# f32r products for the RG-LRU projections of a hybrid decoder layer, with a ring of 7 and later 13 buffers

## The chip, the cores and the metric

The kernel runs on the 8 cores of one Trainium2 chip. Each core has its own engines: TensorE (PE) for matrix products, VectorE (DVE), ScalarE (ACT), GpSimd (POOL), SyncE (SP) and 16 DMA engines. Each core computes 64 of the 512 tokens and reads nearly all weights itself; the cores exchange nothing. The metric is the device time in microseconds of the slowest core, and the lower the better.

## The reference

One decoder layer, all in float32, with D = 2048 and 512 tokens:

```python
proj = x @ w_in + b_in                       # 2048 -> 6 x 2048
xr, gr, ca, cg, g_rnn, g_conf = split(proj)
xr = causal_dwconv(xr, rnn_conv_w, rnn_conv_b)           # width 4
r = sigmoid(blockwise(xr, w_a) + b_a); i = sigmoid(blockwise(xr, w_x) + b_x)
log_a = -8 * r * softplus(-lam); a = exp(log_a)
h = scan(h * a + sqrt(1 - a * a) * (i * xr))             # over the tokens
y_rnn = (h * gelu(gr)) @ w_rnn_out
c = silu(layer_norm(causal_dwconv(ca * sigmoid(cg))))    # width 31
y_conf = c @ w_conf_out + b_conf_out
x = LN(ALPHA * x + (sigmoid(g_rnn) * y_rnn + sigmoid(g_conf) * y_conf) @ w_mix_out)
x = LN(ALPHA * x + cross_attention(x, mem))              # 4 heads, 256 rows of memory
x = LN(ALPHA * x + peer(x))   # 8 heads choose 16 of 16384 experts per token, rows of peer_u and peer_v
```

## The kernel before

**Data.** A core holds a window of 512 tokens ending with its own 64 (the recurrence runs over the whole window; the first window tokens are masked where they don't exist). Weights come as tiles of 128 x 2048 f32 (1 MB), each used once, in one fixed order (`load_order`), issued by SyncE into a ring of 13 buffers. The load of a tile waits until TensorE is done with the tile that had the buffer before (`tile_used`); SyncE works in order, so a load that waits holds up all loads behind it.

**The mixer** is written out by hand in 16 steps. The first four window tiles (`FIRST`) come ahead, then in step c:

- `xr(c)` (line 438): 16 products of 128 x 128 weights with 512 tokens, added up in one PSUM bank. It multiplies one xr tile with the whole window of x (`x_window`). It is in one piece, ahead of the step's other tiles.
- the tiles of `SLOTS[c]`: window tiles of ca and cg (lines 413 and 417: 64 own tokens and 32 tokens ahead of them, the halo), then square tiles (line 402: 64 own tokens, 4 products of 512 columns) of gr, grnn, gconf, rnn and cfo. gr, grnn, gconf and rnn all add up in PSUM pair 3, one after the other: the first tile of each waits until VectorE has taken the one before out of it (`gr_bias`, `grnn`, `gconf`).
- `lru_gates(c)` (line 449) in the middle of the step's tiles: two products of the step's convolved channels.

**VectorE** goes through the same 16 steps in order. In a step: `lru_first` (line 968, takes the projection out of PSUM and so waits for `xr(c)`), `lru_conv` (line 978, three taps; the one before them, `conv_0`, is ScalarE's line 770), most of the step's conformer taps (`TAP_SLOTS`; two instructions each, lines 997 and 998), `lru_second` (lines 1005 to 1026: the recurrence with its scan, waits for the gates and ScalarE's functions) with up to three taps put in its holes. What a later square tile needs is done at the head of the step (`grnn` at step 9, `gconf` at step 11, before `lru_first`) or behind `lru_conv` (`gr_bias` at step 7, the affine part of the conformer norm at step 12); `conf_out`, which the first cfo tile needs, ends step 12.

**ScalarE** also goes in order: `conv_0`, at steps 2 and 5 the copies into `conf_window` (line 761), and the functions of `lru_second`.

**Behind the mixer** stand w_mix_out, the cross-attention (q, k, v, xo), the expert choice, the dots with rows of peer_u (line 724: f32r products that spread a token's row; line 1318: the dots) and the sums with rows of peer_v (line 741). The expert rows are gathered into the same 13 buffers.

At X, the end of `xr(15)`, SyncE issues the load of `mem` (line 339), since `mem` lies where `x_window` was; the last rnn tiles (`REST`) are issued ahead of it and the mix tiles behind it.

## Time and profile before

| | us |
|---|---|
| median of 3 runs (1215.43 to 1220.92) | 1216.71 |
| profiled execution | 1214.84 |
| its span on the slowest core (core 0) | 1213.0 |
| spans of the eight cores | 1202.7 to 1213.0 |
| TensorE busy with products | 996.7 |
| VectorE busy | 453.6 |
| ScalarE busy | 158.6 |
| read from HBM, per core | 373.94 MB |

The span runs from a core's first to its last instruction. Busy times are sums over the span, so they say nothing of a single stretch; the kernel passes through stages with different limits. In the rows below, L438 is line 438 of the kernel, "out<-in" names the tensors written and read, and "idle before <-" tells what ended an engine's idle time. An f32 product shows as two MATMUL instructions, an f32r product as one. PEld is the loading of weights.

### The profile page before, as it was taken

The numbers are of one execution on the slowest core, as the hardware profiler recorded it, in microseconds if no ns is written. First come the engines' busy times: TensorE is split into PE (matmuls) and PEld (weight loads), VectorE is DVE, ScalarE is ACT, GpSimd is POOL, SyncE is SP. The second block draws the span as 40 slices with busy tenths as digits, with TensorE's granted clock in tenths as the row PEclk, the third lists the DMA queues.
The fourth block names the chain that finished last, engine by engine and source line by source line (L and its number), as shares of the span: only waits on it lengthen the run. The fifth ranks groups of instructions, "written<-read, shape, count | busy, mean of one in ns | idle before, by whom it ended". The sixth has DMA issues, their size and how long they took to land.

```text
span 1213.0 us, 10225 instructions; the slowest of 8 cores (1202.7 to 1213.0 us)
## 1 busy us (share of the span) xinstructions
PE 996.7 (82%) x4168; PEld 377.4 (31%) x4168; DVE 453.6 (37%) x831; ACT 158.6 (13%) x217; POOL 124.4 (10%) x144
## 2 busy tenths in 40 slices
PE   4999999998999999988868997744697678666665
PEld 0333322433333333333313542442243232111111
DVE  0213155567656542231001100259999972000001
ACT  0112122222222322210001100100000000000000
POOL 0000000000000000000000001042233333332310
PEclk9999999998999999989899999877557856999999
DMA  9999887688699998899999999989999999999996
GB/s 303 291 329 319 245 286 236 206 293 285 190 292 346 324 341 276 279 329 347 342 336 345 341 336 347 333 241 344 318 336 342 335 338 343 332 344 340 337 337 220
DMA packets 54846, 376.18 MB, mean 310 GB/s; under 512 B 6392, under 2 KB 7032, under 8 KB 10000
## 3 DMA queue, kind: packets, MB, share of 16 engines
q1 hardware_dynamic: 35040, 238.42, 59.2%
q0 software_dynamic: 18432, 134.23, 32.4%
q10 hardware_dynamic: 1328, 2.88, 1.1%
q8 instruction: 33, 0.54, 0.2%
q14 instruction: 13, 0.11, 0.0%
HBM read 373.94 MB, written 0.52 MB: 309 GB/s over the span
## 4 chain that ended last, share of the span: by engine, by line
PE 48%; DMA 30%; issue 9%; DVE 6%; SPq 4%; another core or an unknown queue 2%; ACT 1%; POOL 0%; DVEq 0%; POOLq 0%
PE psum L438 17%; DMA ring<-d_peer_v,expert_rows 16%; PE psum L402 15%; PE psum L413 4%; DMA ring<-d_peer_u,expert_rows 3%; DMA ring<-d_xo 3%; DMA ring<-d_k 3%; DMA ring<-d_q 3%; DMA ring<-d_mix 2%; PE psum L449 2%; PE psum L620 2%; DVE work L1318 2%; PE psum L417 2%; DMA ring<-d_ca 2%
## 5 line engine op out<-in xcount | busy, mean ns | idle before, releaser
L438 PE MATMUL psum<-x_window,ring 128*128 128x512 f32 x512 | 224.0, 595 | 0.1
L741 PE MATMUL psum<-ring,act_spread 128*64 128x512 f32 x512 | 125.0, 614 | 65.3 <-DMA ring<-d_peer_v,expert_rows 65.3
L724 PE MATMUL psum<-x_rows,pick_row 128*128 128x512 f32 x256 | 127.0, 612 | 32.9 <-DVE work L1318 32.7
L1318 DVE SCALAR_TENSOR_TENSOR work<-ring,psum 128x1024 f32<-128x1024 f32 x128 | 147.4, 1218 | 9.5 <-DMA ring<-d_peer_u,expert_rows 8.2
L438 PEld LDWEIGHTS psum<-x_window,ring 128*128 128x128 f32 x512 | 96.0, 190 | 126.0 <-issue 125.4
L402 PE MATMUL psum<-ring,work 128*64 128x512 f32 x384 | 92.9, 623 | 25.3 <-DMA ring<-d_xo 10.6
L1157 DVE SCALAR_TENSOR_TENSOR residual<-residual,psum 128x1024 f32<-128x1024 f32 x3 | 3.7, 1222 | 246.2 <-PE psum L741 195.4
L402 PE MATMUL psum<-ring,x_window 128*64 128x512 f32 x384 | 87.8, 609 | 4.4 <-DVE work L1090 4.4
L724 PEld LDWEIGHTS psum<-x_rows,pick_row 128*128 128x128 f32 x256 | 54.7, 265 | 104.0 <-DVE work L1318 103.5
L413 PE MATMUL psum<-ring,x_window 128*64 128x512 f32 x256 | 71.7, 639 | 17.4 <-DMA ring<-d_cg 16.1
L741 PEld LDWEIGHTS psum<-ring,act_spread 128*64 128x64 f32 x512 | 32.4, 138 | 158.5 <-DMA ring<-d_peer_v,expert_rows 108.9
L390 POOL DMA_INDIRECT ring<-d_peer_u,expert_rows x64 | 60.1, 939 | 176.6 <-DVE work L1318 102.4
L371 POOL MEMSET act_spread<- 128x4096 f32 x1 | 3.5, 3512 | 727.9 <-DVE work L1034 727.9
L390 POOL DMA_INDIRECT ring<-d_peer_v,expert_rows x64 | 59.9, 936 | 136.3 <-PE psum L741 105.9
L968 DVE SCALAR_TENSOR_TENSOR lru_padded<-psum,vec,mask 128x512 f32<-128x512 f32 x16 | 12.0, 751 | 161.1 <-PE psum L438 151.3
L402 PEld LDWEIGHTS psum<-ring,work 128*64 128x64 f32 x384 | 27.4, 142 | 86.3 <-issue 41.5
L402 PEld LDWEIGHTS psum<-ring,x_window 128*64 128x64 f32 x384 | 26.9, 140 | 61.4 <-issue 51.1
L997 DVE TENSOR_TENSOR conv<-conf_window,vec 128x512 f32<-128x512 f32 x62 | 42.7, 689 | 1.3
L978 DVE SCALAR_TENSOR_TENSOR lru_conv<-lru_padded,vec,lru_conv 128x512 f32<-128x512 f32 x48 | 36.1, 752 | 16.6 <-ACT lru_conv L770 15.4
L998 DVE TENSOR_TENSOR conv<-conv 128x512 f32<-128x512 f32 x60 | 41.5, 692 | 2.1
L770 ACT ACTIVATE lru_conv<-lru_padded,vec 128x512 f32<-128x512 f32 x16 | 13.0, 813 | 223.8 <-DVE lru_padded L968 223.8
L417 PE MATMUL psum<-ring,x_window 128*32 128x256 f32 x512 | 42.0, 401 | 0.0
(207 smaller groups left out, 724.8 us busy)
## 6 DMA issues: line engine op xcount, KB each, us to landing
ring<-d_cg SPq DMA_DIRECT2D x16, 1024.0 KB, 23.1
ring<-d_xr SPq DMA_DIRECT2D x16, 1024.0 KB, 19.4
ring<-d_ca SPq DMA_DIRECT2D x16, 1024.0 KB, 21.1
ring<-d_gr SPq DMA_DIRECT2D x16, 1024.0 KB, 15.4
ring<-d_grnn SPq DMA_DIRECT2D x16, 1024.0 KB, 12.4
ring<-d_gconf SPq DMA_DIRECT2D x16, 1024.0 KB, 19.3
ring<-d_rnn SPq DMA_DIRECT2D x16, 1024.0 KB, 19.2
ring<-d_cfo SPq DMA_DIRECT2D x16, 1024.0 KB, 17.5
```

The lines of the kernel that those rows point to most:

```text
L390: pool.indirect_dma_start(ring[g % SLOTS_ALL][:, :], None, dram["peer_u" if g < OWN else "peer_v"], bass.IndirectOffsetOnAxis(ap=rows[:, t ...
L402: ins = pe.matmul(psum[k * OWN:(k + 1) * OWN, 2 * p + b, :], lhs_k, tile(t)[:, k * w + b * BANK:k * w + (b + 1) * BANK], start=first, stop ...
L413: pe.matmul(win_own[t[0][:2]][b * OWN:(b + 1) * OWN, :], xown(k), tile(t)[:, r * HALF + b * BANK:r * HALF + (b + 1) * BANK], start=k == 0, ...
L417: ins = pe.matmul(win_halo[t[0][:2]][b * HALO:(b + 1) * HALO, :], x[:, (k + 1) * SEQ - WIN:(k + 1) * SEQ - OWN], tile(t)[:, r * HALF + b * ...
L438: ins = pe.matmul(xr_bank, tile(("xr", c))[:, k * P:(k + 1) * P], x[:, k * SEQ:(k + 1) * SEQ], start=k == 0, stop=k == KC - 1)
L449: ins = pe.matmul(psum[:, 2 + j, :], gw[:, start:start + P], xc[:, :], start=True, stop=True)
L724: ins = pe.matmul(psum[:, 2 + 2 * (i % 3) + b, :], pick[:, t * QUAD:(t + PARTS) * QUAD], x_rows[:, k * HALF + b * BANK:k * HALF + (b + 1) ...
L741: ins = pe.matmul(psum[k * OWN:(k + 1) * OWN, b, :], spread[:, n * OWN:(n + 1) * OWN], ring[g % SLOTS_ALL][:, k * HALF + b * BANK:k * HALF ...
L978: dve.scalar_tensor_tensor(xc[:, :], xp[:, k:k + SEQ], col("rnn_w", k * KC + c), xc[:, :], ALU.mult, ALU.add).then_inc(V.sem, V.mark(f"con ...
L997: own(dve.tensor_tensor(product, src, weights_of("conf_w", h, k), ALU.mult), f"tap{h}_{k}")
L998: own(dve.tensor_tensor(acc, acc, product if k else weights_of("conf_b", h), ALU.add), f"conv_add{h}_{k}")
L1318: dve.scalar_tensor_tensor(junk[k][:, :], ring[t % SLOTS_ALL][:, k * HALF:(k + 1) * HALF], 1.0, pair(1 + i % 3), ALU.mult, ALU.mult, accum ...
```

## The change

- The projection `xr` and the gate products are computed from split operands. ScalarE copies an operand to f32r (`hi`), VectorE subtracts that from the f32 value (`lo`), and TensorE adds up three f32r products (hi x hi, hi x lo, lo x hi) in place of one f32 product. Split are: x once at the start (`x_hi`, `x_lo`, four pieces of 2048 columns), the weights of every step in two halves (`w_his`, `w_los`, done one step ahead, behind the short convolution), the gate weights (`gw_hi`, `gw_lo`) and the convolved channels (`xc_hi`, `xc_lo`).
- x and the xr tiles now come through the ring; an own copy of the last 96 tokens (`x96`) is loaded ahead of all.
- The two copies of x take room, so the ring has 7 buffers; 6 more lie where x_hi and x_lo were and are used from `REST[0]` (rnn 12) on. Their first loads wait for the end of `xr(15)` (`xr_half` at 32).
- `xr(c)` is cut in four pieces. In all steps but 0 and 5, the first piece stands ahead of the step's tiles and each other piece ahead of tiles 1, 2 and 3; the gates stand ahead of tile 6 or, in shorter steps, behind the last one. In steps 0 and 5 the four pieces stand together.
- The window tiles' own part is cut in 32-column pieces with a tile position, as the halo part already was. `FIRST` has six tiles instead of four.
- The slots are dealt out anew (5 to 7 square tiles a step from step 3 on), window 0 is gated in step 1, window 1 in step 3, `gr_bias` comes at step 5, `grnn` at step 8, and the conformer taps go to steps 2 to 10. `gr_bias` and the affine part of the conformer norm now stand behind the weights' split on VectorE.

```diff
-SLOTS_ALL = 13
+RING, MORE = 7, 6
+SLOTS_ALL = RING + MORE
...
-    slots = [window0[4:10], window0[10:], gr[:4] + window1[:3], window1[3:10], window1[10:] + gr[4:5], gr[5:12], gr[12:],
-             grnn[:7], grnn[7:], gconf[:HK], gconf[HK:], early[:6], early[6:11], early[11:] + cfo[:4], cfo[4:10], cfo[10:]]
-    return window0[:4], slots, late
+    slots = [window0[6:], gr[:3] + window1[:8], window1[8:], gr[3:9], gr[9:],
+             grnn[:6], grnn[6:11], grnn[11:], gconf[:6], gconf[6:11], gconf[11:], early[:6], early[6:11],
+             early[11:] + cfo[:5], cfo[5:11], cfo[11:]]
+    return window0[:6], slots, late
...
-    order = []
-    for q, t in enumerate(FIRST):
+    order = FIRST[:2]
+    for q, t in enumerate(FIRST[2:]):
         order += [("xw", q), t]
     order += [("xr", 0)]
     for c, tiles in enumerate(SLOTS):
         for i, t in enumerate(tiles):
             order.append(t)
-            if i == len(tiles) // 2 and c + 1 < KC:
+            if i == 1 and c + 1 < KC:
                 order.append(("xr", c + 1))
...
         xp = sb("lru_padded", [P, RNN_K - 1 + SEQ], ctx=actx)
         la, ix, av, tv, sq = (sb(f"lru_{n}", [P, SEQ], ctx=actx) for n in ("la", "ix", "a", "tanh", "root"))
-        gw = sb("lru_gates", [P, 2 * GATES], ctx=actx)
+        gw = sb("lru_gates", [P, GATES], ctx=actx)
+        gw_hi, gw_lo = (sb(f"lru_gates_{n}", [P, 2 * P], F32R, actx) for n in ("hi", "lo"))
+        xc_hi, xc_lo = (sb(f"lru_conv_{n}", [P, SEQ], F32R, actx) for n in ("hi", "lo"))
...
         cstat = sb("conf_stats", [P, 4 * OWN], ctx=actx)
-        x = sb("x_window", [P, KC * SEQ], ctx=actx)
+        x96 = sb("x_window", [P, KC * WIN], ctx=actx)
+        w_hi = [sb(f"w_hi{i}", [P, HALF], F32R, actx) for i in range(2)]
+        w_lo = [sb(f"w_lo{i}", [P, HALF], F32R, actx) for i in range(2)]
+        x_hi = sb("x_hi", [P, KC * SEQ], F32R, actx)
+        x_lo = sb("x_lo", [P, KC * SEQ], F32R, actx)
         actx.close()
...
                 def load(t):
-                    if t[0] == "xw":
-                        sp.dma_start(x[:, t[1] * D:(t[1] + 1) * D], dram["xw"][t[1]]).then_inc(x_in[t[1]], 16)
-                        return
-                    if before[t] is not None:
-                        sp.wait_ge(tile_used.sem, tile_used.at(before[t]))
+                    old = before[t]
+
+                    if old is None:
+                        if place[t] >= RING:
+                            sp.wait_ge(xr_half, 2 * KC)
+                    elif old[0] == "xw":
+                        sp.wait_ge(x_lo_made, old[1] + 1)
+                    elif old[0] == "xr":
+                        sp.wait_ge(w_lo_made, 2 * old[1] + 2)
+                    else:
+                        sp.wait_ge(tile_used.sem, tile_used.at(old))
                     n = dram[t[0]].shape[-1]
                     sp.dma_start(tile(t)[:, 0:n], dram[t[0]][t[1]]).then_inc(loaded[place[t]], 16)
...
+                        load_row(sp, "b_ca0", gfm)
                     if t == ("xr", 0):
...
-                                      start=k == 0, stop=k == KC - 1)
+                            for g in range(OWN // HALO):
+                                to, own = b * OWN + g * HALO, x96[:, k * WIN + (1 + g) * HALO:k * WIN + (2 + g) * HALO]
+                                pe.matmul(win_own[t[0][:2]][to:to + HALO, :], own,
+                                          tile(t)[:, r * HALF + b * BANK:r * HALF + (b + 1) * BANK],
+                                          start=k == 0, stop=k == KC - 1, tile_position=(0, to))
                         for b in range(P // HALO):
                             ins = pe.matmul(win_halo[t[0][:2]][b * HALO:(b + 1) * HALO, :],
...
-                def xr(c):
-
-                    in_ring(pe, ("xr", c))
+                def xr(c, part):
+
+                    s, k0 = part // 2, part % 2 * HK // 2
+                    pe.wait_ge(x_lo_made, part + 1)
                     if c:
                         pe.wait_ge(V.sem, V.at(f"xp{c - 1}"))
-                    for k in range(KC):
-                        ins = pe.matmul(xr_bank, tile(("xr", c))[:, k * P:(k + 1) * P], x[:, k * SEQ:(k + 1) * SEQ],
-                                        start=k == 0, stop=k == KC - 1)
-                    ins.then_inc(tile_used.sem, tile_used.mark(("xr", c)))
+                    pe.wait_ge(w_lo_made, 2 * c + s + 1)
+                    for k in range(k0, k0 + HK // 2):
+                        kk = s * HK + k
+                        wh, wl = w_hi[s][:, k * P:(k + 1) * P], w_lo[s][:, k * P:(k + 1) * P]
+                        xh, xl = x_hi[:, kk * SEQ:(kk + 1) * SEQ], x_lo[:, kk * SEQ:(kk + 1) * SEQ]
+                        pe.matmul(xr_bank, wh, xh, start=kk == 0, stop=False)
+                        pe.matmul(xr_bank, wh, xl, start=False, stop=False)
+                        ins = pe.matmul(xr_bank, wl, xh, start=False, stop=kk == KC - 1)
+                    if part % 2:
+                        ins.then_inc(xr_half, 1)
 
                 def lru_gates(c):
-                    pe.wait_ge(gw_in[c // GATE_PAIR % 2], 16 * (c // GATE_PAIR // 2 + 1))
-                    pe.wait_ge(V.sem, V.at(f"conv{c}_{RNN_K - 1}"))
+                    pe.wait_ge(V.sem, V.at(f"gw_lo{c}"))
+                    pe.wait_ge(V.sem, V.at(f"xc_lo{c}"))
                     if c:
                         pe.wait_ge(A.sem, A.at(f"thi{c - 1}"))
                     for j in range(2):
-                        start = (c % (2 * GATE_PAIR)) * 2 * P + j * P
-                        ins = pe.matmul(psum[:, 2 + j, :], gw[:, start:start + P], xc[:, :], start=True, stop=True)
+                        wh, wl = gw_hi[:, j * P:(j + 1) * P], gw_lo[:, j * P:(j + 1) * P]
+                        pe.matmul(psum[:, 2 + j, :], wh, xc_hi[:, :], start=True, stop=False)
+                        pe.matmul(psum[:, 2 + j, :], wh, xc_lo[:, :], start=False, stop=False)
+                        ins = pe.matmul(psum[:, 2 + j, :], wl, xc_hi[:, :], start=False, stop=True)
                     ins.then_inc(E.sem, E.mark(f"gates{c}"))
...
-                for q, t in enumerate(FIRST):
-                    pe.wait_ge(x_in[q], 16)
+                pe.wait_ge(x96_in, 16)
+                for t in FIRST:
                     window_tile(t)
                 for c in range(KC):
-                    xr(c)
-                    if c == 2:
-                        pe.wait_ge(const_in, 16)
-                        window_transposes(0)
+                    between = 0 if c in (0, 5) else 3
+                    for part in range(4 - between):
+                        xr(c, part)
                     if c == 5:
-                        window_transposes(1)
-                    if c == 7:
                         pe.wait_ge(A.sem, A.at("gr_tm"))
                         pe.wait_ge(V.sem, V.at("gr_tm"))
                         transposes("gr", xres, 3)
-                    if c == 12:
-                        conf_stat(1)
                     for i, t in enumerate(SLOTS[c]):
-                        if i == (len(SLOTS[c]) + 1) // 2:
+                        if between and 1 <= i <= between:
+                            xr(c, i)
+                        if i == between:
+                            if c == 3:
+                                window_transposes(1)
+                            if c == 12:
+                                conf_stat(1)
+                        if i == between + 3:
                             lru_gates(c)
...
@@ -496,7 +524,10 @@
                         if n in ("cg0", "ca0", "ca1"):
                             window_tile(t)
                         elif n == "cg1":
-                            pe.wait_ge(A.sem, A.at("cwin0_1"))
+                            if k == 0:
+                                pe.wait_ge(const_in, 16)
...
                                 taken = "gr_bias" if n == "grnn" else "grnn"
                                 pe.wait_ge(V.sem, V.at(taken))
                             square_tile(3, xown(k), t, k == 0, k == KC - 1)
+                    if len(SLOTS[c]) <= between + 3:
+                        lru_gates(c)
...
 
             @block.scalar
             def _(act):
+                def w_his(c, s):
+                    in_ring(act, ("xr", c))
+                    if c:
+
+                        act.wait_ge(xr_half, 2 * c + s - 1)
...
                                        src.rearrange("p (j b t) -> p b j t", b=P // n, t=n),
                                        ACT.Copy, scale=0.5).then_inc(A.sem, A.mark(f"cwin{k}_{i}"))
 
+                def gates_hi(c):
+                    act.wait_ge(gw_in, 16 * (c // GATE_PAIR + 1))
+                    if c:
+                        act.wait_ge(E.sem, E.at(f"gates{c - 1}"))
+                    start = c % GATE_PAIR * 2 * P
+                    act.activation(gw_hi[:, :], gw[:, start:start + 2 * P], ACT.Copy).then_inc(A.sem, A.mark(f"gw_hi{c}"))
+
+                def load_gates(c):
...
                         act.wait_ge(V.sem, V.at(f"ix{c - 1}"))
                     act.activation(xc[:, :], xp[:, 0:SEQ], ACT.Identity, scale=col("rnn_w", c),
                                    bias=col("rnn_b", c)).then_inc(A.sem, A.mark(f"conv{c}_0"))
+                    gates_hi(c)
+                    act.wait_ge(V.sem, V.at(f"conv{c}_3"))
+                    act.activation(xc_hi[:, :], xc[:, :], ACT.Copy).then_inc(A.sem, A.mark(f"xc_hi{c}"))
...
+                for q in range(4):
+                    in_ring(act, ("xw", q))
+                    act.activation(x_hi[:, q * D:(q + 1) * D], tile(("xw", q))[:, :], ACT.Copy).then_inc(x_hi_made, 1)
+                for s in range(2):
+                    w_his(0, s)
+
...
-                        window_tanh(c // 5)
-                    if c == 7:
+                    if c in (1, 3):
+                        window_tanh(c // 2)
+                    if c == 5:
                         act.wait_ge(tile_used.sem, tile_used.at(("gr", KC - 1)))
                         first_bank("gr_tm", xres, 3)
-                    if c == 8:
...
-                    if c in (2, 5):
-                        window_in(c // 5)
-                    if c == 2:
+                    if c in (1, 3):
+                        window_in(c // 2)
+                    if c == 1:
...
+                        load_row(act, "b_ca1", gfm)
+                    if c + 1 < KC:
+                        w_his(c + 1, 0)
...
+                def w_los(c, s):
+                    dve.wait_ge(w_hi_made, 2 * c + s + 1)
+                    dve.tensor_tensor(w_lo[s][:, :], tile(("xr", c))[:, s * HALF:(s + 1) * HALF],
+                                      w_hi[s][:, :].bitcast(F32), ALU.subtract).then_inc(w_lo_made, 1)
+
...
+                    dve.wait_ge(xr_half, 2 * c + 2)
                     if c:
...
+                    dve.wait_ge(A.sem, A.at(f"gw_hi{c}"))
+                    dve.tensor_tensor(gw_lo[:, :], gw[:, start:start + 2 * P], gw_hi[:, :].bitcast(F32), ALU.subtract)\
+                       .then_inc(V.sem, V.mark(f"gw_lo{c}"))
+                    dve.wait_ge(A.sem, A.at(f"xc_hi{c}"))
+                    dve.tensor_tensor(xc_lo[:, :], xc[:, :], xc_hi[:, :].bitcast(F32), ALU.subtract)\
+                       .then_inc(V.sem, V.mark(f"xc_lo{c}"))
 
...
+                for q in range(4):
+                    dve.wait_ge(x_hi_made, q + 1)
+                    dve.tensor_tensor(x_lo[:, q * D:(q + 1) * D], tile(("xw", q))[:, :],
+                                      x_hi[:, q * D:(q + 1) * D].bitcast(F32), ALU.subtract).then_inc(x_lo_made, 1)
+                for s in range(2):
+                    w_los(0, s)
 
...
-                        window_gate(c // 5)
-                    if c == 7:
+                    if c in (1, 3):
+                        window_gate(c // 2)
+                    if c == 5:
                         dve.wait_ge(tile_used.sem, tile_used.at(("gr", KC - 1)))
                         second_bank("gr_tm", xres, 3)
-                    if c == 9:
+                    if c == 8:
 
                         dve.wait_ge(tile_used.sem, tile_used.at(("grnn", KC - 1)))
...
-                    if c == 7:
+                    if c + 1 < KC:
+                        w_los(c + 1, 0)
+                        w_los(c + 1, 1)
+                    if c == 5:
 
                         dve.wait_ge(E.sem, E.at("T_gr"))
```

## Rows read from the trace of the kernel before

**Rows 1.** The head of the page.
```profile
span 1213.0 us, 10225 instructions; the slowest of 8 cores (1202.7 to 1213.0 us)
```

**Rows 2.** The chain of waits in order of time, around X: start us, us, what.
```profile
495.21 13.93 PE psum L438 x32
...
541.31 29.64 DMA ring<-d_mix
```

**Rows 3.** Busy time by stretches, core 0; last: granted clock, DMA share, GB/s.
```profile
100.00:500.00 400.00, 395.01 (x1494) 144.68 (x1493) 203.33 (x285) 102.83 (x130) 0.00 (x0) 0.99 0.86 280
540.00:550.00 10.00, 10.00 (x50) 3.79 (x48) 0.00 (x0) 1.02 (x1) 0.00 (x0) 1.00 1.00 351
```

**Rows 4.** Timeline of TensorE, steps 4 and 5: start us, us, engine, line.
```profile
202.07 1.98 PE L449 MATMUL psum<-lru_conv,lru_gates 128*128 128x512 f32 x4
203.98 1.08 PE L413 MATMUL psum<-ring,x_window 128*64 128x512 f32 x4
204.99 0.64 PE L417 MATMUL psum<-ring,x_window 128*32 128x256 f32 x8
...
212.16 14.00 PE L438 MATMUL psum<-x_window,ring 128*128 128x512 f32 x32
...
227.43 7.09 PE L402 MATMUL psum<-ring,x_window 128*64 128x512 f32 x32
```

**Rows 5.** f32r products of the dots stage: tile pick_row (ns min/median/max), timeline.
```profile
L724 PE MATMUL psum<-x_rows,pick_row x256: 388/628/797, 830.5 to 1003.3; 128*128 128x512 f32 x128
...
938.87 0.74 PE L724 MATMUL psum<-x_rows,pick_row 128*128 128x512 f32 x2 [0.41 <-DVE work L1318]
...
938.87 0.30 PEld L724 LDWEIGHTS psum<-x_rows,pick_row 128*128 128x128 f32 x2 [0.84 <-DVE work L1318]
```

**Rows 6.** Timeline of VectorE, step 9, whose projection ended at 346.6 us.
```profile
346.73 0.75 DVE L968 SCALAR_TENSOR_TENSOR lru_padded<-psum,vec,mask 128x512 f32<-128x512 f32 x1 [10.64 <-PE psum L438]
348.44 2.33 DVE L978 SCALAR_TENSOR_TENSOR lru_conv<-lru_padded,vec,lru_conv 128x512 f32<-128x512 f32 x3 [0.96 <-ACT lru_conv L770]
350.68 0.68 DVE L997 TENSOR_TENSOR conv<-conf_window,vec 128x512 f32<-128x512 f32 x1
...
357.94 0.69 DVE L1005 SCALAR_TENSOR_TENSOR lru_la<-lru_la,mask 128x512 f32<-128x512 f32 x1
...
366.08 0.22 DVE L1026 SCALAR_TENSOR_TENSOR h_own<-lru_la,work 128x64 f32<-128x64 f32 x1
```

**Rows 7.** Splits of 1024 elements (groups by line); ScalarE's timeline, projection ended at 117.8.
```profile
L915 ACT ACTIVATE x_hi<-residual 128x1024 fp32r<-128x1024 f32 x1 | 1.0, 1048 | 0.0
L1219 DVE TENSOR_TENSOR x_lo<-residual,x_hi 128x1024 fp32r<-128x1024 f32 x1 | 1.2, 1225 | 0.9 <-ACT x_hi L915 0.9
...
119.92 0.37 ACT L761 ACTIVATE conf_window<-psum 128x256 f32<-128x256 f32 x1
```

**Rows 8.** Timeline of VectorE, step 12, whose projection ended at 433.0 us.
```profile
440.15 1.23 DVE L1100 TENSOR_TENSOR conv<-conv,vec 128x1024 f32<-128x1024 f32 x1
...
449.85 1.22 DVE L1121 SCALAR_TENSOR_TENSOR conv<-conv 128x1024 f32<-128x1024 f32 x1
```

**Rows 9.** Timeline of TensorE, step 7: four tiles behind an idle stretch; that stretch's clock (third from last).
```profile
284.58 9.37 PE L402 MATMUL psum<-ring,x_window 128*64 128x512 f32 x32 [4.39 <-DVE work L1090]
...
284.58:294.00 9.42, 9.42 (x33) 2.87 (x34) 7.18 (x9) 1.06 (x1) 0.00 (x0) 0.75 0.82 237
```

**Rows 10.** Timeline of TensorE, the first projection.
```profile
32.99 14.00 PE L438 MATMUL psum<-x_window,ring 128*128 128x512 f32 x32
```

**Rows 11.** Timeline of SyncE's queue around X.
```profile
484.60 7.54 SPq L318 DMA_DIRECT2D ring<-d_rnn  x4
509.17 0.38 SPq L339 DMA_DIRECT2D mem<-d_mem  x1
...
510.47 31.17 SPq L318 DMA_DIRECT2D ring<-d_mix  x16
```

87 lines of the change are left out of this document (47 added, 40 removed).

## The prediction

> **What bounds the kernel now.** Start with the page's head and the chain of waits in order of time [rows 1, 2]. Of a 1213.0 us span, the mixer (projections, RG-LRU, conformer branch) runs to about 531 us. In its 16 steps the chain is TensorE almost without a break: the projection of step 15 (x32), squares, gates, the next stretch. From 541 us on the chain is made of waits for weight tiles (d_mix here, then d_q, d_k and most of the rest). The view by stretches says the same [rows 3]: from 100 to 500 us TensorE is busy 395.0 of 400 us while the DMA moves 280 GB/s; in 540 to 550 us the DMA moves 351 GB/s. So before 531 us TensorE sets the pace, after it the DMA does. What the change is worth is how much earlier the DMA gets to the tiles behind the mixer. The end of step 15's projection is the point to follow, call it X: 495.21 + 13.93 = 509.1 us [rows 2].
>
> **TensorE's own work.** From the timeline of TensorE [rows 4]: a projection takes 13.9 us (14.00 less the overlap of the last one), 32 instructions of 0.429 us and 0.2 us of starting up; four square tiles take 7.02 us, so 1.72 us each and 0.15 us per group; a gate pair takes 1.91 us (202.07 to 203.98); half a window tile takes 1.01 + 0.57 = 1.58 us, a whole one 3.16 us. The f32 product is two instructions, 0.858 us in all.
>
> What an f32r product of 128x512 costs can be read off the dots stage [rows 5]: two of them take 0.74 us from first start to last end, one alone at least 0.388 us, typically 0.40 there, so 0.34 us lies between the starts; 0.11 us of this is the first weight load (two take 0.30 us, each 0.19). That leaves 0.229 us per product in a stream, each with its own weights. Bounds: 0.34 us (if no load were hidden) and 0.21 us (half of 0.429, were the loads free). I take 0.229: a new load of 0.19 us fits behind it. Projection: 48 x 0.229 = 11.0 us plus 0.2 us for every piece, 2.95 us a piece; saved 13.9 - 11.8 = 2.1 us a step in four pieces, and each of the three squares in between pays 0.15 us of its own. Gates: 6 x 0.229 + 0.2 = 1.57 us, saves 0.34.
>
> Window tiles: the own part is cut in 32-column pieces, as the halo part is already. Between the 64-wide and the 32-wide form the stream breaks (four 64-wide instructions should need 2 x 0.429 = 0.86 us and take 1.01; eight 32-wide ones of 256 columns should need 0.43 us and take 0.57). With one form I expect 2 x (0.86 + 0.43) = 2.6 us a tile. The other end is no gain, 3.16 us: + 0.56 us for each of 26 tiles after the first projection, 15 us.
>
> **What VectorE and ScalarE have to do per step.** Times count from the end of step c's projection. In the timeline of VectorE [rows 6] the evacuation starts 0.15 us behind it and the third tap of the short convolution ends at 4.1 us. Now follow, in this order on VectorE, the splits: ScalarE writes xc_hi (512 elements, about 0.65 us) and the two halves of the next weights (1.05 us each [rows 7]), VectorE subtracts (1.22 us per half [rows 7]). So xc_lo is there at 5.65 us and the second w_lo at 8.5 us, 4.35 us later than VectorE would have been free before. gw_lo hides behind ScalarE. Then the taps, 1.45 us each (350.68 to 357.94 is five of them), and the recurrence, which with three taps in its holes took from 357.94 to 366.30: 8.4 us. With 7 taps VectorE is free at 8.5 + 4 x 1.45 + 8.4 = 22.7 us.
>
> TensorE in a step of five or six tiles: gates can start at 5.65 us, since only two or three squares (3.6 or 5.3 us) stand ahead of them. They end at 7.2; four pieces and three single squares are 4 x 2.95 + 3 x 1.87 = 17.4 us; the next projection ends at 24.6 us. Before, a step of six took 26.4 us. VectorE (22.7) is just inside. So an undisturbed step gains about 2 us, not more.
>
> **Where the alternation meets VectorE.** Before, the 13.9 us projection stood ahead of each step's tiles and covered VectorE's previous step. Now the first tile comes one piece after it, at 7.2 + 2.95 = 10.2 us. In four places that tile waits for something VectorE does only after the splits and taps:
> - Step 8: gconf 0 needs the PSUM bank taken out ("grnn"), which stands behind all of step 7 on VectorE: 22.7, r_first 0.7, 1.2 for the copy: 24.7 us instead of 10.2. 14.5 us of idle TensorE. Step 7 to 8: 24.7 + 3 x 1.87 + 3 x 2.95 = 39.2 us.
> - Step 11: rnn 0 needs "gconf" behind step 10 (five taps): 21.2 us instead of 10.2; the step takes 35.7 us.
> - Step 13: cfo 0 needs "conf_out". Before, that ended 9.7 us after the affine part, which ended 4.3 us after the convolution (8.4 us after the projection) [rows 8]; with the splits' 4.35 us ahead of it the affine part ends at 12.7, conf_out at 22.4, against 15.0: 7.4 us; the step takes 22.4 + 2 x 1.87 + 2 x 2.95 = 32.1 us.
> - Step 5: the projection is one lump (11.2 us, from 9.1 to 20.3 after step 4's), gr_tm waits for step 4's eight taps (24.15 + 0.7), the transposes wait for it 4.5 us; grnn 0 needs gr_bias, which now stands behind the splits: 24.85 + 4.1 + 4.35 + 1.2 = 34.6 us, a wait of 8 us where before it was 4.39 [rows 9]. Steps 4 to 6: 64.2 us.
> A fifth, smaller: in step 1 the first cg1 tile waits for ScalarE's copies into conf_window, which came right behind conv_0 (done 2.5 us after the projection [rows 7]) and now stand behind conv_3 and xc_hi: 5.9 us, no squares left to cover it; 4.4 us idle.
>
> **Start.** Before, the first projection started at 32.99 us [rows 10], when nine tiles of 1 MB had come (3.4 us each). Now 11 tiles, x96 and two rows of biases stand ahead, 3.5 tiles more: 33.0 + 3.5 x 3.4 = 44.9 us. Then the split of the weights' first half, 2.3 us, and 11.2 us of products in one group: the projection of step 0 ends at 58.4 us instead of 46.9. Two more window tiles are done by then.
>
> **The sum for X.** Ends of the projections. Step 0: 58.4. Ten window tiles and gates (26 + 1.9) and step 1's pieces among squares (17.4): 103.7. Then 5.9 of waiting, eight window tiles and gates (22.7), step 2's pieces among window tiles (20.05): step 2 at 152.3. Five window tiles and gates (14.9), 17.4: step 3 at 184.6 (VectorE, with ten taps and the gating of the second window, is ready at about 184.4, just in time). In step 3 ScalarE's two copies into conf_window push the first w_lo to 8.15: + 8.15 + 17.4: step 4 at 210.2. + 64.2: step 6 at 274.4. Then 24.6, 39.2, 24.6, 24.6, 35.7, 24.6, 32.1, 24.6, 24.6 for steps 7 to 15: 529.0 us. Before it was 509.1: 19.9 us late.
>
> Price of the clock: after the 4.39 us of idling four tiles took 9.37 us instead of 7.02, 2.35 us more [rows 9]; the granted clock over them is 0.75, so it stood at the lower of its two levels for half the time [rows 9]. Six waits of 4.4 us and more: 6 x 2.35 = 14.1 us.
>
> Behind X: before, SyncE issued rnn 12 to 15 at 484.6 us, ahead of X, and at X the load of mem and then the mix tiles [rows 11]. Now rnn 12 goes to the first of the six new buffers and so waits for X itself. Four tiles more stand between X and the first DMA-bound tile: 4 x 1.049 MB at 351 GB/s [rows 3], 3.0 us each, 12.0 us. From there on everything is behind the DMA and moves as a whole. The smaller ring costs little by itself: a step loads six or seven tiles, 7 x 3.0 = 21 us and some 2 us until a load lands, against 24.6 us; were it the bound, 1 us a step or 7 us in all.
>
> Profiled execution: 1214.84 us (1.8 above its span) + 19.9 + 14.1 + 12.0 = 1260.8 us. The median shown is 1.9 us above the profiled execution: 1263 us.
>
> **A rule against the change.** From 100 to 500 us the slowest core is 99% busy at a granted clock of 0.99, the upper of the two levels [rows 3]. So the sum has no term for a clock that falls under load. The Trainium skill, "TensorE: Matmul & The Clock Gate", Part 1, says that three cores of a die running dense matmuls bring the die to 13/16 of the clock. No stretch here shows that; with it, 410 us of TensorE work (below) would be 23% longer.
>
> **Rivals.**
> - *Faster, 1188 us, 0.13.* VectorE's order does not hold the first tiles up (the evacuations at steps 8 and 11 come early enough). It decides at 10.2 us behind each projection: if VectorE is there, TensorE runs its own work only. From 58.4: 26 window tiles (68 us), 74 squares (127), 15 projections of 11.0 (165), 15 gate pairs (21), transposes 5, starting up of pieces and groups 24: 410 us, X at 468 us; 1214.8 - 41 + 12 = 1186, at the median 1188. For it: the work removed is real. Against it: 22.7 us of VectorE rows.
> - *Half hidden, 1231 us, 0.08.* The six waits are 50 us together; if VectorE comes to half of them in time, 25 us of waiting and 7 us of low clock go: 1263 - 32.
> - *The ring starves (+ 7 us), or the window tiles gain nothing (+ 15 us):* inside the forecast's range, as is a product of 0.21 us (- 7).
> - *The clock falls under the f32r streams, 1340 us, 0.04.* The four tiles of [rows 9] took 1.33 times as long with part of them at the lower level. 410 us x 0.33 = 135 us, of which the waits hide some 50. Against it: the full clock in [rows 3].
>
> **Numbers.** Forecast 0.75, its own range 1240 to 1285 us. To leave out no more than 2 in 10: 1212 to 1285. Less than 0.5% (6 us) a measurement of this kernel can't tell from no change. Slower: 0.75 + 0.04 + 0.05 of the half-hidden case = 0.84; same 0.03; faster 0.13.
>
> **What would show it.** Right: TensorE idle some 14 us at gconf 0, 11 at rnn 0, 8 at cfo 0 and before grnn 0, released by VectorE; products 0.23 us apart; windows of 2.6 us; step 15's projection ending between 520 and 550 us; d_rnn 12 issued at its end. Wrong: those tiles find their banks free, or the projection's end comes before 500 us.

## The result, and the profile after

| | median | lowest to highest | runs |
|---|---|---|---|
| before | 1216.5 us | 1214.28 to 1308.73 | 10 |
| changed | 1266.38 us | 1258.09 to 1320.9 | 10 |

The ratio is 1.0406, interval [1.036, 1.0452]: the change costs 4.1%, where 1263 us had been forecast. The profiled execution of the changed kernel took 1258.99 us. In some executions a pair of cores is held at a granted clock of 0.8125 for a while; so the experiments are compared by core 0 and by the ratio to the kernel before that ran beside them.

The head of the page, its busy times and its slices, changed kernel:

```profile
span 1257.2 us, 11537 instructions; the slowest of 8 cores (1249.2 to 1257.2 us)
...
PE 975.9 (78%) x4712; PEld 445.3 (35%) x4712; DVE 517.3 (41%) x899; ACT 211.9 (17%) x285; POOL 124.5 (10%) x144
...
PE   4798999699598797976776899783599887666665
...
DVE  1342187847668464440200110048999974000001
```

The span grew by 44.2 us against [rows 1]. Each slice is 31 us. In the kernel before, TensorE's row stood at 8 or 9 from slice 2 to slice 17; here it dips to 7, 6 and 5. The waits of TensorE up to 560 us, changed kernel, core 6 (engine, line, the releaser, us in total, times, the longest):

```profile
PE psum L430 <- DMA ring<-d_cg: 26.5, 7, 9.5
PE psum L417 <- DVE work L1161: 14.0, 1, 14.0
PE psum L473 <- DVE lru_conv_lo L1058: 12.6, 9, 2.0
PE psum L417 <- DVE work L1165: 8.9, 1, 8.9
PE psum L417 <- DVE work L1180: 7.2, 1, 7.2
PE psum L417 <- DVE conv L1212: 7.1, 1, 7.1
PE psum L430 <- ACT conf_window L804: 4.2, 1, 4.2
PE psum L445 <- DVE residual L1114: 3.4, 1, 3.4
```

Before, this list had a single wait for VectorE inside the mixer, the 4.39 us of [rows 9]. Now L1161 is the copy "grnn" ahead of gconf 0 (step 8), L1165 the "gconf" copy ahead of rnn 0 (step 11), L1180 gr_bias ahead of grnn 0 (step 5), L1212 conf_out ahead of cfo 0 (step 13), L804 the conf_window copies (step 1), L1114 the gr residual (step 5), and L1058 the xc_lo that the gates want, nine times. The first row is mostly the wait for the first weights, as before.

The longest of them as TensorE's timeline shows it, step 8 (start us, us, instruction, idle before it):

```profile
309.98 0.39 PE L462 MATMUL psum<-x_hi,w_lo 128*128 128x512 f32 x1
310.30 3.65 PE L417 MATMUL psum<-ring,x_window 128*64 128x512 f32 x16
315.94 0.47 PE L473 MATMUL psum<-lru_conv_hi,lru_gates_hi 128*128 128x512 f32 x1 [1.98 <-DVE lru_conv_lo L1058]
...
317.77 0.39 PE L461 MATMUL psum<-x_lo,w_hi 128*128 128x512 f32 x1
318.00 0.40 PE L462 MATMUL psum<-x_hi,w_lo 128*128 128x512 f32 x1
...
320.08 0.39 PE L462 MATMUL psum<-x_hi,w_lo 128*128 128x512 f32 x1
334.43 3.68 PE L417 MATMUL psum<-ring,x_window 128*64 128x512 f32 x8 [13.97 <-DVE work L1161]
...
341.34 1.94 PE L417 MATMUL psum<-ring,x_window 128*64 128x512 f32 x8
```

And what VectorE does meanwhile, the same kernel:

```profile
310.41 0.75 DVE L1041 SCALAR_TENSOR_TENSOR lru_padded<-psum,vec,mask 128x512 f32<-128x512 f32 x1 [3.95 <-PE psum L462]
...
315.14 0.69 DVE L1058 TENSOR_TENSOR lru_conv_lo<-lru_conv,lru_conv_hi 128x512 fp32r<-128x512 f32 x1 [0.36 <-ACT lru_conv_hi L828]
316.09 2.36 DVE L1013 TENSOR_TENSOR w_lo<-ring,w_hi 128x1024 fp32r<-128x1024 f32 x2 [0.26 <-ACT w_hi L789]
...
332.32 0.19 DVE L1103 COPY h_own<-lru_la 128x64 f32<-128x64 f32 x1
332.55 0.69 DVE L1202 SCALAR_TENSOR_TENSOR h_own<-h_own,work 128x512 f32<-128x512 f32 x1
333.16 1.22 DVE L1161 TENSOR_TENSOR work<-psum,residual 128x1024 f32<-128x1024 f32 x1
```

TensorE has one piece done at 320.5 us, and VectorE works almost without a gap from the splits to L1161 (13.37 of the 13.90 us of the wait). The tile behind the piece needs the last instruction of that list. Its 3.68 us instead of 1.94 are the clock, as the stretches of core 6 show (third from last: the granted clock; last: GB/s):

```profile
100.00:500.00 400.00, 340.98 (x1720) 179.12 (x1722) 234.47 (x319) 128.96 (x169) 0.00 (x0) 0.93 0.76 251
320.50:334.40 13.90, 0.00 (x0) 0.00 (x0) 13.37 (x20) 3.86 (x5) 0.00 (x0) 0.67 0.93 315
334.40:351.20 16.80, 16.77 (x62) 8.73 (x64) 0.05 (x1) 0.00 (x0) 0.00 (x0) 0.87 0.37 130
351.20:375.80 24.60, 24.34 (x104) 12.77 (x104) 19.89 (x28) 11.02 (x14) 0.00 (x0) 1.00 0.71 208
```

Where [rows 3] had TensorE busy 395 of 400 us at a clock of 0.99, it is now busy 341 us at 0.93. X, the end of step 15's projection, moved from 509.1 us on core 0 to 546.2 us on core 6, 37.1 of the 44.2 us. In the mean of the eight cores it moved from 509.2 to 543.7 us, by 34.5 us, and the span by 44.7 us.

SyncE's queue around X, core 6:

```profile
546.28 3.07 SPq L341 DMA_DIRECT2D ring<-d_rnn  x4
549.39 0.49 SPq L357 DMA_DIRECT2D mem<-d_mem  x1
...
550.95 39.12 SPq L341 DMA_DIRECT2D ring<-d_mix  x16
```

The last four rnn tiles are issued at X and not 25 us ahead of it [rows 11]; the mix tiles follow.

### The profile page after: what moved, and what is told of

It is laid out like the page before. It is cut to its first block, busy times and chain, and to the rows that moved or that the text cites. A ratio compares the mean times of both kernels' runs of the same rounds, so it can differ in the third digit from the quotient of the medians.

```text
span 1257.2 us, 11537 instructions; the slowest of 8 cores (1249.2 to 1257.2 us)
## 1 busy us (share of the span) xinstructions
PE 975.9 (78%) x4712; PEld 445.3 (35%) x4712; DVE 517.3 (41%) x899; ACT 211.9 (17%) x285; POOL 124.5 (10%) x144
## 4 chain that ended last, share of the span: by engine, by line
DMA 40%; PE 33%; DVE 14%; issue 9%; ACT 2%; SPq 1%; DVEq 0%; POOL 0%; ACTq 0%; POOLq 0%
DMA ring<-d_peer_v,expert_rows 15%; PE psum L417 9%; DMA ring<-d_peer_u,expert_rows 5%; DMA ring<-d_mix 5%; PE psum L460 4%; PE psum L461 3%; PE psum L462 3%; DMA ring<-d_k 3%; DMA ring<-d_q 3%; DMA ring<-d_xo 2%; DMA ring<-d_cg 2%; PE psum L430 2%; PE psum L655 2%; DVE lru_conv L1051 2%; DVE work L1409 2%
## 5 line engine op out<-in xcount | busy, mean ns | idle before, releaser
L759 PE MATMUL psum<-x_rows,pick_row 128*128 128x512 f32 x256 | 141.4, 681 | 23.6 <-DVE work L1409 23.5
L460 PE MATMUL psum<-x_hi,w_hi 128*128 128x512 f32 x256 | 108.9, 425 | 3.4 <-DVE w_lo L1013 3.4
L417 PE MATMUL psum<-ring,x_window 128*64 128x512 f32 x384 | 94.2, 625 | 22.0 <-DVE work L1161 14.0
L461 PE MATMUL psum<-x_lo,w_hi 128*128 128x512 f32 x256 | 102.7, 401 | 0.0
L462 PE MATMUL psum<-x_hi,w_lo 128*128 128x512 f32 x256 | 101.6, 397 | 0.0
L759 PEld LDWEIGHTS psum<-x_rows,pick_row 128*128 128x128 f32 x256 | 61.7, 299 | 102.2 <-DVE work L1409 101.7
L430 PE MATMUL psum<-ring,x_window 128*32 128x512 f32 x512 | 72.5, 639 | 31.3 <-DMA ring<-d_cg 26.5
L460 PEld LDWEIGHTS psum<-x_hi,w_hi 128*128 128x128 f32 x256 | 49.4, 193 | 53.4 <-issue 44.0
L462 PEld LDWEIGHTS psum<-x_hi,w_lo 128*128 128x128 f32 x256 | 49.2, 192 | 11.7
L461 PEld LDWEIGHTS psum<-x_lo,w_hi 128*128 128x128 f32 x256 | 49.7, 194 | 8.7
## 6 DMA issues: line engine op xcount, KB each, us to landing
ring<-d_rnn SPq DMA_DIRECT2D x16, 1024.0 KB, 12.6
```

The costliest lines, as they stand in the source:

```text
L417: ins = pe.matmul(psum[k * OWN:(k + 1) * OWN, 2 * p + b, :], lhs_k, tile(t)[:, k * w + b * BANK:k * w + (b + 1) * BANK], start=first, stop ...
L430: pe.matmul(win_own[t[0][:2]][to:to + HALO, :], own, tile(t)[:, r * HALF + b * BANK:r * HALF + (b + 1) * BANK], start=k == 0, stop=k == KC ...
L460: pe.matmul(xr_bank, wh, xh, start=kk == 0, stop=False)
L461: pe.matmul(xr_bank, wh, xl, start=False, stop=False)
L462: ins = pe.matmul(xr_bank, wl, xh, start=False, stop=kk == KC - 1)
L759: ins = pe.matmul(psum[:, 2 + 2 * (i % 3) + b, :], pick[:, t * QUAD:(t + PARTS) * QUAD], x_rows[:, k * HALF + b * BANK:k * HALF + (b + 1) ...
```

## Experiments

The theory T: the products got cheaper as worked out, and what makes the kernel slower is the alternation alone, since it takes away the projection that stood between VectorE's previous step and the tile that needs it; a smaller part is the last four rnn tiles loaded behind X. Its first rival: the alternation is harmless, and the splits (their work on VectorE, their later start, the smaller ring) cost the time. Its second: no wait matters much, and the clock does it.

| run | median | before, run beside it | ratio, interval | X, core 0 | of it at 0.8125 | span, core 0 |
|---|---|---|---|---|---|---|
| changed, as above | 1266.38 | 1216.5 | 1.0406 [1.036, 1.0452] | 544.7 | 0 | 1255.4 |
| r1_after (changed, again) | 1268.33 | 1215.87 | 1.0397 [1.0288, 1.0505] | 544.0 | 0 | 1259.2 |
| r0_before (before, one execution) | 1221.1 | 1215.87 | none | 509.0 | 0 | 1213.3 |
| e1_lumps | 1236.61 | 1266.83 | none | 490.5 | 105 | 1203.7 |
| e8_lumps_again | 1251.47 | 1294.02 | none | 478.8 | 0 | 1193.6 |
| e10_lumps_third | 1202.07 | 1216.91 | 0.9798 [0.9764, 0.9832] | 475.6 | 0 | 1185.8 |
| e2_three_lumps | 1261.0 | 1266.83 | none | 525.3 | 60 | 1239.6 |
| e3_late_rnn | 1279.23 | 1266.83 | 1.0099 [1.007, 1.0129] | 546.7 | 45 | 1249.9 |
| e4_alternate | 1296.8 | 1266.83 | 1.0239 [1.0209, 1.0269] | 574.9 | 57 | 1277.5 |
| e7_alternate_mild | 1309.22 | 1294.02 | none | 557.0 | 42 | 1262.4 |
| e5_window_form | 1203.72 | 1215.87 | 0.9885 [0.9795, 0.9976] | 499.3 | 0 | 1200.7 |
| e6_lumps_and_order | 1196.99 | 1215.87 | 0.9784 [0.9678, 0.989] | 473.1 | 0 | 1179.4 |
| e9_lumps_and_order_again | 1245.6 | 1294.02 | none | 478.6 | 15 | 1185.6 |

X and the spans are those of the profiled execution. "Of it at 0.8125" is how many us ahead of X core 0 spent at that clock; each costs a busy TensorE up to 0.19 us. All experiments but e10_lumps_third ran on one chip, in three groups some minutes apart; the kernel before took 1267, 1216 and 1294 us beside them.

**The alternation taken out (e1_lumps, e8_lumps_again, e10_lumps_third: one program).**

```diff
-                    between = 0 if c in (0, 5) else 3
+                    between = 0
```

The places of the gates, of window 1's transposes and of the second conformer statistic hang on `between` too: the gates now stand ahead of tile 3 of the step, behind the whole projection.

> The changed kernel with the four pieces of every projection put together again ahead of the step's tiles (as in steps 0 and 5). Theory 'order' (the pieces bring the first tile to TensorE 8 us earlier than before, and VectorE is then still in the step before): the waits at gconf 0, rnn 0 and cfo 0 (14.0, 8.9 and 7.1 us in the changed kernel) shrink to under 3 us each, the restarts between pieces (1 us a step) go, the projection of step 15 ends at 470 to 490 us instead of 546, and the time falls by 60 to 75 us to 1190 to 1205 us, below the kernel before. Theory 'ring' (seven buffers can't cover an 11 us projection, the alternation is what keeps the DMA running): new waits for weight tiles behind each projection, and 1240 us or more.

> The changed kernel with between = 0 in every step, the same program as e1_lumps, on another chip. Theory A (the f32r projection saves about 20 us of TensorE ahead of X and the alternation alone turns it into a loss): X at about 490 us on core 0, 1185 to 1195 us where the kernel before takes 1216, a ratio of 0.974 to 0.983. Theory B (e1_lumps looked fast only because the kernel before was slow on that chip, 1266.8): 1205 to 1217 here, a ratio of 0.99 to 1.00.

> The changed kernel with between = 0 in every step once more, for a ratio to the kernel before on a chip whose cores stay at one clock. Theory A (splitting and ring win about 30 us together on an undisturbed core, as core 0 of e8_lumps_again had it with a span of 1193.6 us against 1213 for the kernel before, and the alternation alone costs some 60 us, 1255.4 on core 0 of the changed kernel): 1188 to 1202 us against 1216, a ratio of 0.977 to 0.988. Theory B (splitting and ring by themselves win nothing that outlives the mixer): 1210 to 1220, a ratio of 0.995 to 1.003.

The medians of the first two, 1237 and 1251 us, missed what was expected (1190 to 1205, 1185 to 1195), and the kernel before itself took 1267 and 1294 us beside them; in their profiled executions core 6 spent 438 and 531 us at the clock of 0.8125. e8_lumps_again ran on the chip of e1_lumps and not, as its expectation says, on another; e10_lumps_third did run on another, and gave the interval: splits, ring, slots and window tiles without the alternation are 2.0% faster than the kernel before. The window tiles' form alone gave 1.2% in the kernel before (e5_window_form below). What the f32r products, the smaller ring and the new slots are worth one by one, no run shows. TensorE's waits of e10_lumps_third up to 560 us, core 0:

```profile
PE psum L430 <- DMA ring<-d_cg: 26.8, 7, 10.1
PE psum L417 <- DMA ring<-d_mix: 15.5, 15, 4.7
PE psum L417 <- DVE work L1180: 8.4, 1, 8.4
PE psum L473 <- DVE lru_conv_lo L1058: 3.3, 10, 0.6
...
PE psum L417 <- DVE work L1161: 2.2, 1, 2.2
...
PE psum L430 <- ACT conf_window L804: 1.0, 1, 1.0
```

The changed kernel's core 0, for comparison:

```profile
PE psum L473 <- DVE lru_conv_lo L1058: 12.6, 9, 2.1
PE psum L417 <- DVE work L1161: 12.5, 1, 12.5
PE psum L417 <- DVE work L1165: 10.4, 1, 10.4
```

L1165 and L1212 are gone, L1161 fell from 12.5 to 2.2, and only gr_bias stayed, since step 5 was a lump already. X comes at 475.6 us, 33.5 ahead of the kernel before. This is near the rival "faster, 1188 us" of the prediction, which put TensorE's own work at X = 468. So T holds and its first rival falls.

The 69.1 us between core 0 of the two kernels can be added up. Waits: gconf 0 10.3, rnn 0 10.4, cfo 0 7.1, gates 9.3, gr residual 2.7, conf_window 3.2, gr_bias -0.5, together 42.5. Low clock behind the four long waits that are new, 2.35 each [rows 9]: 9.4. Streams broken and started again: a step of six tiles takes 24.6 us in the changed kernel and 23.6 here (428.4 to 452.0), 1.0 us in 14 steps: 14. And step 15's first three tiles now stand ahead of X: 5.6. Together 71.5 us, 2.4 more than measured. Read another way, ahead of X TensorE is idle for 85.9 us in the changed kernel and for 44.2 here, and busy for 458.8 and 431.4: 41.7 us of the 69.1 are waiting, and of the 27.4 us of longer busy time 9.2 are the granted clock of 0.5, 5.6 the three tiles, and 12.6 the breaks, 0.9 us a step. The second rival, the clock alone, is thus worth 9 us and not 69.

**Lumps at the three long waits alone (e2_three_lumps).**

```diff
-                    between = 0 if c in (0, 5) else 3
+                    between = 0 if c in (0, 5, 8, 11, 13) else 3
```

> The changed kernel with the pieces put together only in steps 8, 11 and 13, those whose first tiles wait for VectorE. Theory 'order': gconf 0 still waits until VectorE has finished step 7, but the projection lies ahead of it: step 7's projection end to step 9's takes 55 us instead of 65, step 10's to 12's 53 instead of 61, step 12's to 14's 52 instead of 59; with the clock that no longer falls, 1236 to 1246 us. Theory 'ring': no gain or a loss, 1266 us or more.

Core 0: the waits are 5.8 us at gconf 0 (12.5 before the edit), 0.8 at rnn 0 (10.4) and 2.0 at cfo 0 (7.1); that is 21.4 us of waits less. Steps 8 and 9 together take 57.7 us instead of 64.7, steps 11 and 12 take 52.3 instead of 61.9, steps 13 and 14 take 51.9 instead of 59.2: 23.9 us, the waits and a little of the clock. X gains only 19.4 us, as this core spent 60 us ahead of X (136 in all) at 0.8125, about 11 us of time, and the span 15.8. The median of 1261 us lies above the 1236 to 1246 expected; the kernel before took 1267 beside it, and there is no interval. The waits are thus the cost at the places named; the 34.7 us from here to X of e1_lumps, in whose X there are 45 us more at 0.8125, lie in the steps that still alternate.

**The rnn tiles loaded ahead of the ring's new buffers (e3_late_rnn).**

```diff
-MORE_FROM = REST[0]
+MORE_FROM = LATER[0]
```

> The changed kernel with the six late buffers used from mix 0 on instead of rnn 12, so that rnn 12 to 15 go through the ring of seven and don't wait for the end of step 15's projection. Theory 'four tiles behind X': the mix tiles come some 10 us earlier relative to that end, 1254 to 1258 us. Rival (what stands behind the mixer hides it, since the end was only 44 us later where mix 15 was 47.6 us later): 1262 to 1266 us.

SyncE's queue around X, core 0:

```profile
531.50 7.75 SPq L341 DMA_DIRECT2D ring<-d_rnn  x4
546.75 0.38 SPq L357 DMA_DIRECT2D mem<-d_mem  x1
```

The rnn tiles go out 15 us ahead of X, and the transposes behind the mix stage start 71.4 us behind X, against 81.9 in the changed kernel and 70.8 in the kernel before: 10.5 us, as expected. From X to the end of the span it is 703.2 us, against 710.7 and 703.9. One core is not enough for this, though: in the kernel before alone, this last stretch takes 695.4 to 703.9 us on the eight cores. Their means are 72.0, 79.2 and 68.3 us to the transposes, and 704.7, 709.9 and 699.7 us to the end: the edit wins 7.2 us at the mix stage and 5.3 at the end, where its cores spent 45 to 115 us behind X at 0.8125. The median, 1279 us, missed the 1254 to 1258 expected; its ratio of 1.0099 belongs to a group in which the kernel before took 1266.8 us and the changed kernel was not run, so it can't be set beside 1.0406.

**The alternation alone, put into the kernel before (e4_alternate, e7_alternate_mild).** The f32 projection and the ring of 13 stay (the expectation of e7_alternate_mild says 9); the projection is cut in four groups of eight instructions, and the gates move behind tile 5 or the step's last tile, as in the changed kernel.

```diff
-                    for k in range(KC):
+                    for k in range(4 * part, 4 * part + 4):
...
-                    xr(c)
+                    between = 0 if c in (0, 7) else 3
+                    for part in range(4 - between):
+                        xr(c, part)
...
+                        if between and 1 <= i <= between:
+                            xr(c, i)
```

> The kernel before (f32 products, ring of 13, its own slots) with nothing changed but the projection in four pieces that alternate with tiles 1 to 3 of all steps but 0 and 7, and the gates behind tile 5 or the last one as in the changed kernel. Theory 'order': waits of about 5 us at gconf 0, 8 at rnn 0, 3 at cfo 0, 1 us a step for restarts, some 5 us of lower clock: 1245 to 1255 us. Rival 'only with the split' (VectorE without the splits is early enough, the alternation costs its restarts alone): 1228 to 1234 us.

TensorE's waits up to 590 us, core 0 of e4_alternate:

```profile
PE psum L458 <- DVE work L967: 13.9, 2, 7.2
PE psum L402 <- DVE work L1087: 6.1, 1, 6.1
PE psum L402 <- DVE work L1099: 3.9, 1, 3.9
PE psum L402 <- DVE work L1083: 3.4, 1, 3.4
...
PE psum L402 <- DVE conv L1130: 3.0, 1, 3.0
```

X comes 66 us later than in the kernel before; this core spent 57 us ahead of it at 0.8125 (167 in all), which cost some 9 us. The same tiles wait as in the changed kernel, for shorter; there are no splits on VectorE's path. The largest row was in no expectation: in steps 2 and 5 the transposes of the window (L458) stood behind the whole projection and now stand behind one piece of it. So the run was repeated with lumps there:

```diff
-                    between = 0 if c in (0, 7) else 3
+                    between = 0 if c in (0, 2, 5, 7) else 3
```

> The kernel before (f32 projection, ring of 9) with the projection in four pieces that alternate with the step's first tiles in every step but 0, 2, 5 and 7: in steps 2 and 5 the run e4_alternate had put TensorE behind the four products and then behind the window transposes L458 (7.18 and 6.68 us), which these lumps take away. Theory A (the last chunk of a step comes too late for whatever VectorE makes between its pieces, and the cost is the sum of the waits): X moves back by the 13.9 us of the two transposes, and about 20 us of waits are left (gates 2.3, gr residual 1.9, gr_bias 3.9, gconf 0 3.4, rnn 0 6.1, cfo 0 3.0) against 4.4 before, with 2 to 5 us of clock: X 15 to 21 us after the kernel before, of which some 5 are won back behind X: 1226 to 1234 us where the kernel before takes 1216. Theory B (alternating costs nothing by itself, e4_alternate was slow by its two transposes and its chip): within 5 us of the kernel before, 1211 to 1221.

TensorE's waits for others than the DMA up to 570 us, core 0 of e7_alternate_mild:

```profile
PE psum L402 <- DVE work L1087: 7.8, 1, 7.8
PE psum L402 <- DVE work L1099: 4.0, 1, 4.0
PE psum L450 <- issue: 3.3, 3, 2.3
PE psum L402 <- DVE work L1083: 3.2, 1, 3.2
PE psum L402 <- DVE conv L1130: 3.0, 1, 3.0
```

The transposes wait no more. Yet X comes at 557.0 us, 48 behind the kernel before, and not 15 to 21: my expectation counted the waits and little else. With one more of 0.2 us these waits are 16.5 us more than the kernel before has, and the start is 1.9 us later. The granted clock of 0.5 behind them costs 9 us more than there, the 42 us at 0.8125 about 7. The three tiles moved ahead of X are 5.4 us. That leaves about 8 us for the breaks, 0.6 in each of 12 steps; step 15's stretch of six tiles, with no wait in it, takes 27.1 us against 26.5. Theory B (the alternation costs nothing) can't be ruled out by e4_alternate's interval, since it blames that run's transposes. It is ruled out by the waits above, and by core 0's span in all executions: 1256.5 to 1265.1 us here, 1227.7 to 1238.5 us for the kernel before that ran beside it, on which the same core was granted about the same clock (0.87 to 0.90). The ratio of 1.0117 carries no interval, and its slowest core spent 555 us at the reduced clock.

**The window tiles' form alone (e5_window_form), in the kernel before.**

```diff
-                            pe.matmul(win_own[t[0][:2]][b * OWN:(b + 1) * OWN, :], xown(k),
+                            for g in range(OWN // HALO):
+                                to, own = b * OWN + g * HALO, xown(k)[:, g * HALO:(g + 1) * HALO]
+                                pe.matmul(win_own[t[0][:2]][to:to + HALO, :], own,
```

> The kernel before with the own part of the window tiles in 32-column pieces and nothing else. Theory 'TensorE sets the pace': a window tile takes 2.6 instead of 3.16 us, 28 of them behind the first projection, 16 us less, ratio 0.985 to 0.989. Rival (the DMA takes over while window tiles are multiplied, since it ran at 310 to 340 GB/s there): 8 us or less, ratio 0.993 or more.

Half a window tile, core 1, timeline of TensorE:

```profile
82.00 1.04 PE L415 MATMUL psum<-ring,x_window 128*32 128x512 f32 x8
82.86 0.61 PE L419 MATMUL psum<-ring,x_window 128*32 128x256 f32 x8
83.29 1.04 PE L415 MATMUL psum<-ring,x_window 128*32 128x512 f32 x8
```

From 82.00 to 83.29 is 1.29 us, where [rows 4] gives 1.58 for the same products in two forms. X moved from 509 to 499.3 us on core 0 and to 494.5 on core 1, and the kernel is 1.2% faster. The break between the forms is real; the prediction's rival that the window tiles gain nothing falls.

**A better version (e6_lumps_and_order, e9_lumps_and_order_again: one program).** The changed kernel with lumps in every step, the loads in e3_late_rnn's order, and gr_bias ahead of the split of step 6's weights.

```diff
-MORE_FROM = REST[0]
+MORE_FROM = LATER[0]
...
-                    between = 0 if c in (0, 5) else 3
+                    between = 0
...
-                    if c + 1 < KC:
+                    if c + 1 < KC and c != 5:
...
+                        w_los(6, 0)
+                        w_los(6, 1)
```

> The changed kernel with three edits: all projections in one lump, the late buffers used from mix 0 on, and gr_bias ahead of the split of step 6's weights on VectorE. Theory 'order': the wait for gr_bias falls from 8.4 to 4 us, the mix tiles come 10 us earlier relative to the end of step 15's projection, 15 us less than with lumps alone: ratio to the kernel before 0.955 to 0.967, the fastest of all. Rival (the seven buffers then hold up the DMA ahead of the late rnn tiles, so nothing is won): ratio 0.975 as with lumps alone.

> The same program as e6_lumps_and_order, beside e8_lumps_again, so that the two differ only by the order: the recurrence's last eight tiles loaded ahead of mix instead of behind it, and gr_bias ahead of the chunk 6 split. Theory A (the order wins back what stands behind X, 10.5 us at the mix in e3_late_rnn, and 2 to 3 us of gr_bias): 5 to 12 us faster than e8_lumps_again. Theory B (what the order wins at the mix is mostly given back by later stages that wait for their weights): within 3 us of e8_lumps_again.

It is faster than both kernels, 0.9784 [0.9678, 0.989], though by less than I had expected (0.955 to 0.967). By the ratio alone it can't be told from lumps alone (0.9798 [0.9764, 0.9832]); that takes the two programs beside each other. Over all six executions of each, e9_lumps_and_order_again is 7.2 us shorter than e8_lumps_again in the mean of cores 0 to 3, with 1187.7 against 1194.9 us; in the profiled executions cores 4 to 7 spent over 400 us at 0.8125 in both. There most of it lies behind X: 706.9 us from X to the end against 714.8 on core 0, 706.7 against 714.9 on core 1. Ahead of X, gr_bias is waited for 5.8 us instead of 8.4 (4 were expected). Core 0 doesn't show it, 478.6 against 478.8, since it spent 15 us more at 0.8125, worth 2.8 us; core 1, with the same 15 us, still has X at 470.7 instead of 475.2, and 2.9 of these 4.5 us lie between the projections of steps 5 and 6, where gr_bias is waited for.

**The yardsticks (r1_after, r0_before).**

> The changed kernel once more, unaltered, as the yardstick of this chip: 1.036 to 1.045 times the time of the kernel before, if the loss doesn't depend on the chip; below that if the lower clock that the kernel with lumps showed on some cores takes more from a kernel whose TensorE never pauses.

> A look at the kernel before on this chip. If the chip grants the clock as in the first profile, the projection of step 15 ends at 509 us; each stretch with a lower grant moves it back by what TensorE, busy without a break, loses there.

Both came out as they had the first time, in the ratio (1.0397) and in X (544.0 and 509.0 us), which ties the experiments' core 0 to the two kernels.

## Why the prediction was right, and where it missed

**The mechanism and its sum.** Waits of TensorE, forecast and measured on core 6: gconf 0 14.5 and 14.0; rnn 0 11 and 8.9; gr_bias 8 and 7.2; cfo 0 7.4 and 7.1; gr residual 4.5 and 3.4; conf_window 4.4 and 4.2. Together 49.8 and 44.8 us. VectorE's own work of step 7 took until 332.5 us, 22.1 behind that step's projection, where 22.7 was forecast. All of it could be read ahead because [rows 6] and [rows 8] give VectorE's position to a fraction of a us, and each wait is a difference of two such positions.

**TensorE's own prices.** An f32r product goes every 0.23 us (317.77 and 318.00 above), from [rows 5] 0.229. A window tile takes 2.58 us instead of 3.16, forecast 2.6. A step without a long wait takes 24.6 us, forecast 24.6, of which 2 us are the wait for xc_lo in a step of five tiles.

**The start was mis-sized.** Step 0's projection ended at 61.7 us instead of 58.4 (61.2 in the mean of the eight cores). I had reckoned 3.4 us for each of 3.5 more megabytes; TensorE waited for window weights 7.34, 1.92, 3.43 and 1.32 us, and it stood at the lower clock for some of the time after them.

**The ring starves, but elsewhere.** I had put 0 in the sum and 7 us in the range, evenly over the steps with six or seven tiles. On core 6 it cost 5.5 us: 3.0 between steps 1 and 2, where eight window tiles follow each other in 2.58 us each and the DMA needs about 3 for one [rows 3], 1.2 us among step 14's tiles and 1.4 in two other places; on the other cores it was 0 to 4.9. There the forecast had counted only TensorE's work, though both numbers were in it: a step that eats tiles faster than they can come was the place to look.

**The price of the clock.** 2.35 us a wait held (the 16.7 us from gconf 0 to step 8's end would be 14.5 at the upper level, 2.2 more).

**Behind X.** Forecast: four tiles, 12.0 us, all of it lasting. Measured in the mean of the eight cores: 10.9 us at the end of the mix stage (79.2 against 68.3 us behind X) and 10.2 us at the end of the span (709.9 against 699.7). So "from there on everything is behind the DMA and moves as a whole" held, and four tiles cost 2.7 us each and not 3.0. The slowest cores, core 0 before and core 6 after, show only 7.1 us, but that is their scatter: from the mix stage to the end the eight cores of the kernel before take 627.6 to 636.2 us. The load order doesn't give all of it back: e3_late_rnn wins 5.3 of 10.2 us in that mean, and why no more stays open.

**What balanced.** In the mean of the eight cores X was 34.5 us late where 34.0 were forecast, and 10.2 us more stood behind it where 12.0 were: 44.7 instead of 46.0. Ahead of X, the start (+2.8) and the ring (+2.3 in the mean) were covered by shorter waits (-5 on core 6). That these cancel is luck; the forecast of X is closer than its terms are.

**The rivals.** "Faster, 1188 us" named its condition rightly: VectorE at the first tile 10.2 us behind the projection's end. With lumps gconf 0 could come 22 us behind it, the condition is nearly met (2.2 us of waiting), and two executions of e10_lumps_third took 1192 and 1194 us. "The clock falls under the f32r streams" is not what happened here: 351.2 to 375.8 us is a step with such streams at 1.00, and the level of 0.8125 came in executions of both kernels (in r0_before for 149 us on cores 4 and 5, in r1_after for 148 and 152 us on cores 6 and 7) and in neither of the first two profiled ones.

## What to carry to other kernels

An operation that is interleaved to keep one engine's results coming earlier may have been the cover for another engine: before it is cut, write down for each consumer behind it when its producer is done, on the producer's own timeline. Cutting one stream into pieces also has a price without any wait (here 0.6 to 0.9 us a step for three breaks). Measure a bundle part by part: here one part, the window tiles' form, was worth 1.2%, all parts but the alternation 2.0%, and the alternation cost 6%. And read what stands behind a shared stage from all cores, since one core can be off by more than the effect.
